# Attention scores of two key groups, interleaved over the two halves of the matmul array

### Which function is being tuned?

```python
# per 128-query block n: keys of block n-1 and n; 2 groups k, 4 heads g, head size 64
s = einsum('bnqkgd,bnskd->bnkgqs', qb, kb) * 64 ** -0.5
s = where(mask, s, -1e30)                  # 0 <= t - s < 128
p = softmax(concatenate([s, sink]))[..., :-1]
o = einsum('bnkgqs,bnskd->bnqkgd', p, vb)
attn_branch = (o * silu(attn_z)) @ w_branch_attn
```

### What was edited?

The scores of both groups of a tile become one step of TensorE, `SS`, at the place where group 0 was. It waits for the banks of both, then issues four matmuls: previous key block for group 0 and for group 1, then the own key block for both. The exponentials and masks of group 1 move up in the order of ScalarE and VectorE too.

```diff
         for t in range(NT):
-            pl.give(pl.two("S", s, t, 0))
+            both = pl.two("S", s, t, 0), pl.two("S", s, t, 1)
+            pl.add("SS", s, t)
+            pl.give(both[0])
+            pl.give(both[1])
             if t > 0:
                 chunk("Z", s, t)
             if pend:
...
             yield
-            pl.give(pl.two("S", s, t, 1))
             if t > 0:
                 pz(s, t)
...
-                    elif k == "S":
-                        t, g = st[2], st[3]
+                    elif k == "SS":
+                        t = st[2]
                         if fresh(seen, "dve_rope", nth[("ROT", s, 3)]):
                             e.wait_ge(sem("dve_rope"), nth[("ROT", s, 3)])
-                        bank_free(st)
-                        rq = qT[64 * g:64 * g + 64, :, t * 128:(t + 1) * 128]
+                        bank_free(("S", s, t, 0))
+                        bank_free(("S", s, t, 1))
                         for kb in range(2):
                             sl = (tile_no(s, t) - 1 + kb) % 9
-                            mm = e.matmul(bank(bankof[st] + kb).rearrange("p (j q) -> p j q", j=4),
-                                          lhsT=kT[64 * g:64 * g + 64, sl * 128:(sl + 1) * 128], rhs=rq,
-                                          start=True, stop=True)
-                        mm.then_inc(sem("pe_s"), 1)
+                            for g in range(2):
+                                rows = slice(64 * g, 64 * g + 64)
+                                mm = e.matmul(bank(bankof[("S", s, t, g)] + kb).rearrange("p (j q) -> p j q", j=4),
+                                              lhsT=kT[rows, sl * 128:(sl + 1) * 128],
+                                              rhs=qT[rows, :, t * 128:(t + 1) * 128], start=True, stop=True)
+                                if kb == 1:
+                                    mm.then_inc(sem("pe_s"), 1)
```

### Where does the old version spend its time?

The page is one execution under the profiler, slowest core; times in us unless marked ns, Lnnn a source line. Parts: engine busy times, 40 slices in busy tenths (PEclk is TensorE's granted clock), DMA queues, the critical chain, the costliest instruction groups (busy, mean ns, idle before and its releaser), DMA issues.

```text
span 502.4 us, 7294 instructions; the slowest of 8 cores (494.4 to 502.4 us)
## 1 busy us (share of the span) xinstructions
PE 429.8 (86%) x2322; PEld 198.9 (40%) x2322; DVE 246.7 (49%) x351; ACT 176.8 (35%) x283; POOL 141.9 (28%) x202
## 2 busy tenths in 40 slices
PE   0096789879999998999999989999999888999750
PEld 0082244334444444443444445434444433444320
DVE  1041565857465644665666534673445545332232
ACT  2530644422374424233374225133424321312110
POOL 5200342431224422221346131122341612322121
PEclk9997889989999999999999999999999998999895
DMA  8999389999004000342050001430000004400042
GB/s 158 241 240 194 60 152 182 162 169 165 12 13 155 2 0 2 125 169 84 1 157 12 2 0 43 167 126 0 3 1 0 1 22 168 147 2 0 1 146 104
DMA packets 18773, 42.59 MB, mean 85 GB/s; under 512 B 1328, under 2 KB 7088, under 8 KB 18736
## 3 DMA queue, kind: packets, MB, share of 16 engines
q0 software_dynamic: 11824, 21.63, 22.1%
q1 hardware_dynamic: 6912, 20.49, 13.1%
HBM read 46.97 MB, written 8.39 MB: 110 GB/s over the span
## 4 chain that ended last, share of the span: by engine, by line
PE 66%; DMA 11%; DVE 7%; issue 6%; POOL 5%; ACT 4%; DVEq 0%; ACTq 0%; POOLq 0%; SPq 0%
PE ps L522 37%; DMA sb_w_in<-w_in_l 8%; PE ps L655 7%; PE ps L630 5%; PE ps L641 5%; PE ps L534 4%; PE ps L590 3%; PE ps L564 3%; DMA sb_ro<-x_c 1%; PE ps L606 1%; DMA out_c<-sb_ro 1%; POOL sb_pA L476 1%; DVE sb_ro L896 1%; POOL sb_mT L492 1%; DVE sb_sz L875 1%
## 5 line engine op out<-in xcount | busy, mean ns | idle before, releaser
L522 PE MATMUL ps<-sb_hT,sb_w_in 128*128 128x512 bf16 (+1 forms) x968 | 225.2, 383 | 3.6 <-DMA sb_w_in<-w_in_l 3.6
L522 PEld LDWEIGHTS ps<-sb_hT,sb_w_in 128*128 128x128 bf16 x968 | 93.3, 101 | 117.2 <-issue 24.3
L492 POOL TENSOR_TENSOR sb_mT<-sb_sg 128x512 bf16<-128x512 f32 x32 | 42.3, 1323 | 140.8 <-DVE sb_sg L889 140.8
L655 PE MATMUL ps<-sb_w_out,sb_mT 128*128 128x512 bf16 x256 | 61.9, 394 | 8.2 <-DVE sb_ro L896 4.3
L885 DVE SCALAR_TENSOR_TENSOR sb_sg<-sb_sg,ps 128x512 f32<-128x512 f32 x32 | 21.9, 684 | 50.0 <-PE ps L630 50.0
L740 ACT ACTIVATE sb_sg<-ps 128x512 f32<-128x512 f32 x32 | 19.1, 596 | 75.1 <-POOL sb_mT L492 61.6
L534 PE MATMUL ps<-sb_w_in,sb_hT 128*128 128x128 bf16 (+1 forms) x264 | 40.9, 301 | 4.2 <-DVE sb_hT L778 4.0
L859 DVE TENSOR_TENSOR sb_PT<-sb_PT,sb_msk 128x1024 bf16<-128x1024 bf16 x32 | 26.5, 827 | 34.5 <-ACT sb_PT L726 34.4
L753 ACT ACTIVATE sb_sg<-sb_ro 128x1024 bf16<-128x1024 f32 x16 | 16.9, 1057 | 70.3 <-DVE sb_ro L896 70.3
L655 PEld LDWEIGHTS ps<-sb_w_out,sb_mT 128*128 128x128 bf16 x256 | 25.1, 101 | 39.6 <-issue 15.7
L726 ACT ACTIVATE sb_PT<-ps 128x1024 bf16<-128x1024 f32 x32 | 32.7, 1020 | 13.2 <-PE ps L590 13.0
(11 more groups left out here) (71 smaller groups left out, 434.9 us busy)
## 6 DMA issues: line engine op xcount, KB each, us to landing
sb_ro<-x_c SPq DMA_DIRECT2D x20, 512.0 KB, 3.5
out_c<-sb_ro POOLq DMA_DIRECT2D x16, 512.0 KB, 3.0
sb_xa<-x_c SPq DMA_DIRECT2D x12, 512.0 KB, 7.0
sb_w_in<-w_in_l POOLq DMA_DIRECT2D x4, 1024.0 KB, 43.1
sb_w_in<-w_in_l POOLq DMA_DIRECT2D x2, 2048.0 KB, 38.8
sb_w_out<-w_out_l POOLq DMA_DIRECT2D x1, 2048.0 KB, 55.2
sb_cs<-cosT SPq DMA_DIRECT2D x4, 256.0 KB, 2.8
sb_sn<-sinT SPq DMA_DIRECT2D x4, 256.0 KB, 3.3
```

The source lines that it names most:

```text
L492: e.tensor_tensor(out=mT[:, st[2], :], in0=sg0[:, :], in1=sg1[:, :], op=ALU.add).then_inc(sem("pool_m"), 1)
L522: mm = e.matmul(bank(bankof[st], n), lhsT=w_in[:, kc, c0:c0 + 128], rhs=hT[s % 2][:, kc, 0:n], start=(kc == 0), stop=(kc == 7))
L655: mm = e.matmul(bank(y + half), lhsT=mT[:, kc, t * 128:(t + 1) * 128], rhs=w_out[:, kc, half * 512:(half + 1) * 512], start=(kc == 0), sto ...
```

### What were the times without the change?

| what | value |
|---|---|
| median of three runs | 506.14 us |
| profiled execution: its own time / span of slowest core | 504.13 / 502.4 us |
| TensorE matmuls, busy | 429.8 us (86%) |
| VectorE, busy | 246.7 us (49%) |
| ScalarE, busy | 176.8 us (35%) |
| GpSimd, busy | 141.9 us (28%) |
| chain that ended last, TensorE's share | 66% |
| granted TensorE clock, slowest core | 0.963 |

### Did it help?

The kernel now needs 1.8% more time.

The changed kernel takes 513.93 us (median of four runs, 510.71 to 516.27) beside 505.22 us before: 1.0177 times by the means, interval 1.0099 to 1.0254, about 8.9 us more (8.7 between the medians). The forecast was 505.6 us and nearly even.

The account below looks back on a forecast made before the run. The prediction took TensorE to bound the kernel in the attention stages. From 506.1 us it took off 10 us for joining and added 9.5 us for the new wait: 505.6 us, range 500 to 512.5 us.

Parts of the forecast that it names:

- the two halves work at once: Joined score steps: matmuls on the two array halves run at the same time, saving 7 us more; given 70%.
- halves that don't overlap: Joined score steps, the strongest way to the slower side: 3 us saved, 9.5 paid, time 512.6 us.
- the price of the wait: Joined score steps: all four matmuls wait for the second group's bank pair until sb_go is written; cost 9 to 10 us.
- Blocks 1 and 2 were put at 6 us: Wait for sb_go at the joined step: about 1.0 us on six tiles of these blocks, 6 us.
- Block 3 was put at nothing: Wait for sb_go at the joined step: block 3 has two steps between and pays nothing.
- Block 0 was put at 3 to 4 us net: Wait for sb_go: up to 2.3 us on three tiles, less the 3.0 us that transposes wait now.
- the gain of 10 us: Sixteen joined score steps: 3 us from fewer changes to half the rows and back, 7 us from halves running together.

### Why was the prediction wrong?

**The main cause.** The joined score step waits for `sb_go`, VectorE's gated output of the tile before, because group 1's banks are those that PV filled there; and it waits with little or nothing left to run in between. The profile shows 18.9 us of such waits where the kernel before had none at its scores. With that wait added alone to the kernel before, scores still apart, it took 519.53 us, 15.1 us more. Joining wins some 6 of these back, and 8.9 us remain.

**Right: the two halves work at once, and a joined step costs as much as a single one.** The forecast gave 70% to matmuls on the two halves of the array running together. Four matmuls took 0.54 us to the next step, where two had taken that. The risk that the forecast named, halves that don't overlap (512.6 us), did not come; the time landed near it by another road. The Trainium skill, TensorEngine Tiling (Array Packing), section Key Properties, says that tiles operate independently and can run matmuls in parallel; the trace agrees, with those 0.54 us.

**Wrong: the price of the wait, put at 9 to 10 us.** This is the step that failed; it measured 15.1. The mechanism was right, its size in each block too small. With the wait alone, core 2 took 5.5 us more in block 0, 3.9 each in blocks 1 and 2, and 0.7 in block 3. Blocks 1 and 2 were put at 6 us; their waits showed 3.7 each, 7.4. Block 3 was put at nothing and showed two waits, 0.46 and 0.96 us. Block 0 was put at 3 to 4 us net, from waits of up to 2.3 us; the slowest core showed 3.59, 4.00 and 2.46 us. In the tile of the 4.00, VectorE was still busy with rotary work when PV ended, and its multiply took 1.40 us. Both were so in the kernel before, which had the number already; its timeline, core 1:

```profile
88.78 0.60 PE L590 MATMUL ps<-sb_qT,sb_kT 64*128 64x512 bf16 x2
...
89.32 1.90 PE L534 MATMUL ps<-sb_w_in,sb_hT 128*128 128x512 bf16 x8
...
90.52 1.40 DVE L875 TENSOR_TENSOR sb_sz<-sb_sz,sb_rden 128x512 f32<-128x512 f32 x1 [0.17 <-DVE sb_rden L870]
...
92.96 0.38 PE L615 MATMUL ps<-sb_idb,sb_go 128*128 128x128 bf16 x4 [1.74 <-DVE sb_go L879]
```

The transpose of `sb_go` (L615) waited 1.74 us *behind* a score step (88.78) and `Z`, the projection for the gate (89.32), together about 2.4 us of work. Ahead of both, that is 4.1 us.

**Not in the sum: the clock.** In block 0 TensorE ran longer at the lower of its two levels (1.2 GHz): the granted clock of the block was 0.88 for 0.94, and eight matmuls took 3.60 us for 1.89. The waits for `sb_go` are not the whole of it. On the slowest core such a stretch began before the first of them, behind a wait of 1.68 us for `sb_hT`, and the kernel before had two (eight matmuls in 3.18 and 3.38 us on its slowest core). Two cores with nearly equal waits (18.9 and 18.2 us in all) took 68.5 and 63.3 us for block 0; the first had the low clock ahead of its first wait, the second had not. The slowest core sets the time.

**Wrong by half: the gain of 10 us.** The forecast took all that is taken from TensorE off the end. Its busy time did fall by 9.6 us, but beside the wait only some 6 us reached the end: 1.8 to 2.1 us in blocks 1 to 3, for 2.5 expected, and none in block 0. One reason there is the new order on VectorE: group 1's mask now comes ahead of the write of `sb_hT`, and TensorE's waits for that grew from 4.0 to 5.7 us, which the wait alone did not cause. With the joined step moved behind the transpose the kernel took 505.1 us, no better than before: PV waited 3.9 us for exponentials of both groups in a row, the transposes 2.1 us more, one score step 1.5 us for a bank. Giving PV banks of its own left the time at 512.85 us: the wait at the scores went, and others at the transpose, PV and `Z` came, as all eight banks were in use.

What stays open is why some cores run at the lower clock early in block 0 and others do not, which is where the 5 us between them begin; which cores do differs from one profiled execution to the next.

### What carries over to other kernels?

A wait that is moved forward costs what it cost before plus the work that used to hide it; read both from the trace, stage by stage, and in the stage with the fewest steps in between first. When a joined step needs more buffers at once, look who held the last of them and when it is read. TensorE time saved where VectorE sets the end of a tile's chain can come back as other waits.

### What did the runs show that was not expected?

- The order of the four score matmuls made no visible difference: with one group's pair first, they took 0.54 us as well. The Trainium skill, TensorE: Matmul & The Clock Gate, Part 3 (The mechanism), says that matmuls start and end strictly in program order and only weight loads are pulled ahead; by that, as an estimate, three slots of about 0.22 us would have been needed, 0.65 us. The trace shows otherwise: two matmuls start within 10 ns of each other at 131.53 and two about 0.22 us later. The two late ones carry the semaphore increment, which the kernel gives to the second key block of each group. So the third matmul issued, the first of group 1, started beside the first and ahead of the second.
- Block 0 of the same program differs by up to 6.6 us between cores of one execution (62.1 and 68.7 us) with the clock, while blocks 1 and 2 mostly agree within 0.2 us.
